# First norm of a diffusion trunk: token sums taken with tokens on partitions, and x loaded in eight pieces

### Which function is being tuned?

```python
def rmsnorm(x, g):
    xf = x.astype(jnp.float32)
    y = xf * lax.rsqrt(jnp.mean(xf * xf, axis=-1, keepdims=True) + EPS)
    return (y * g.astype(jnp.float32)).astype(x.dtype)
...
        sh1, sc1, g1, sh2, sc2, g2 = ada_mod(c[:, None, :], ada_w[l], ada_b[l])
...
        hn_lat = rmsnorm(h, norm1_g[l]) * (1.0 + sc1) + sh1
        hn_ctx = rmsnorm(hc, norm1_g[l]) * (1.0 + sc1c) + sh1c
        mix_ctx, mix_lat = token_mixers(hn_ctx, hn_lat, w_in[l], mla_q_norm[l], mla_kv_norm[l], mla_w_uq[l],
```

### What does the change do?

- **Loads:** x comes in eight pieces of two tiles (16 DMAs on SP ahead of the modulation blocks, where there were 8), each with its own semaphore.
- **Squares of odd tiles** no longer go to DVE. PE takes them where they lie: for each of the six groups of 128 tokens it makes the group's squares the stationary operand and a single column of ones the moving one, and adds the result, one number a token, into one column of `i_px`. That is six fp32 matmuls with one moving column for each odd tile. ACT may write the next odd square only when PE has taken the last one (`sq_mm`).
- **Squares of even tiles** are still added by DVE (8 instructions instead of 16). PE takes their sum in the same way at the end, six more such matmuls.
- **Root and reciprocal** are taken on [128, 6], tokens on partitions, instead of [128, 768].
- **Spread:** DVE multiplies the identity matrix by each of the six columns; PE multiplies ones by each of these six diagonals (128 moving columns, fp32); ACT copies the 512 and 256 columns out of PSUM into `rstd`. DVE's `normed(0)` and PE's first products wait for those copies.
- PE runs the spread ahead of the first `ada_block`, and DVE waits for the constants (the identity among them) ahead of the reciprocal.

```diff
-                for n in range(4):
-                    at = slice(4 * n, 4 * n + 4)
+                for n in range(HB):
+                    at = slice(2 * n, 2 * n + 2)
...
                 for k in range(KT):
-                    if k % 4 == 0:
-                        act.wait_ge(x_ld[k // 4], 32)
+                    if k % 2 == 0:
+                        act.wait_ge(x_ld[k // 2], 32)
                     if k >= 2:
-                        act.wait_ge(acc_ok, k - 1)
+                        act.wait_ge(sq_mm if k % 2 else acc_ok, k // 2)
                     nc.scalar.activation(st[k % 2][:, :], x32(k), ACT.Square).then_inc(sq_ok, 1)
                 act.wait_ge(ss_mm, 1)
-                nc.scalar.activation(rstd[:, 0:SEQ], px[:, 0, :], ACT.Sqrt, bias=eps[:, 0:1],
-                                     scale=1.0 / DM).then_inc(rt, 1)
-                nc.scalar.activation(rstd[:, SEQ:TOK], px[:, 1, 0:CTX], ACT.Sqrt, bias=eps[:, 0:1],
-                                     scale=1.0 / DM).then_inc(rt, 1)
-                act.wait_ge(acc_ok, KT)
+                nc.scalar.activation(rcol[:, :], px[:, 0, 0:KEYT], ACT.Sqrt, bias=eps[:, 0:1], scale=1.0 / DM).then_inc(rt, 1)
+                act.wait_ge(sp_mm, 1)
+                nc.scalar.activation(rstd[:, 0:SEQ], px[:, 1, :], ACT.Copy).then_inc(rc, 1)
+                nc.scalar.activation(rstd[:, SEQ:TOK], px[:, 2, 0:CTX], ACT.Copy).then_inc(rc, 1)
...
-                for k in range(KT):
+                for k in range(0, KT, 2):
                     dve.wait_ge(sq_ok, k + 1)
...
-                        dve.wait_ge(acc_ok, k)
-                        nc.vector.tensor_tensor(ssum, ssum, st[k % 2][:, :], ALU.add).then_inc(acc_ok, 1)
+                        dve.wait_ge(acc_ok, k // 2)
+                        nc.vector.tensor_tensor(ssum, ssum, st[0][:, :], ALU.add).then_inc(acc_ok, 1)
+                dve.wait_ge(c_ld, 128)
                 dve.wait_ge(rt, 1)
-                nc.vector.reciprocal(rstd[:, 0:SEQ], rstd[:, 0:SEQ]).then_inc(rs, 1)
-                dve.wait_ge(rt, 2)
-                nc.vector.reciprocal(rstd[:, SEQ:TOK], rstd[:, SEQ:TOK]).then_inc(rs, 1)
-                dve.wait_ge(rs, 2)
+                nc.vector.reciprocal(rcol[:, :], rcol[:, :]).then_inc(rs, 1)
+                dve.wait_ge(rs, 1)
+                for t in range(KEYT):
+                    nc.vector.tensor_scalar(st[0][:, t * P:(t + 1) * P], ident2[:, :], rcol[:, t:t + 1], None, ALU.mult).then_inc(dg, 1)
+                dve.wait_ge(rc, 2)
...
                 pe.wait_ge(const, 3)
-                pe.wait_ge(acc_ok, KT)
-                nc.tensor.matmul(px[:, 0, :], ones[:, :], ssum[:, 0:SEQ], start=True, stop=True)
-                nc.tensor.matmul(px[:, 1, 0:CTX], ones[:, :], ssum[:, SEQ:TOK], start=True, stop=True).then_inc(ss_mm, 1)
+
+                def column_sums(squares, first, last):
+                    for t in range(KEYT):
+                        mm = nc.tensor.matmul(px[:, 0, t:t + 1], squares[:, t * P:(t + 1) * P], ones[:, 0:1], start=(first and t == 0), stop=last,
+                                              skip_group_check=True)
+                    return mm
+                for k in range(1, KT, 2):
+                    pe.wait_ge(sq_ok, k + 1)
+                    column_sums(st[1], k == 1, False).then_inc(sq_mm, 1)
+                pe.wait_ge(acc_ok, HB)
+                column_sums(ssum, False, True).then_inc(ss_mm, 1)
+                for t in range(KEYT):
+                    pe.wait_ge(dg, t + 1)
+                    to = px[:, 1, t * P:(t + 1) * P] if t < QT else px[:, 2, (t - QT) * P:(t - QT + 1) * P]
+                    mm = nc.tensor.matmul(to, ones[:, :], st[0][:, t * P:(t + 1) * P], start=True, stop=True, skip_group_check=True)
+                mm.then_inc(sp_mm, 1)
                 pe.wait_ge(silu_ok, 1)
```

More of the change, by code:

```diff
@@ L205, in stage_front @@
         warm = sb("i_root_warm", [P, 1], F32, ctx)
+        rcol = sb("i_rstd_columns", [P, KEYT], F32, ctx)
         pt = [ps(f"i_ps{s}", [P, 1024], ctx) for s in range(2)]
@@ L222, in stage_front @@
         cc_ld = sem("n_cond_loaded")
-        x_ld = [sem(f"n_x_loaded{n}") for n in range(4)]
+        x_ld = [sem(f"n_x_loaded{n}") for n in range(HB)]
         blk_ld = [sem(f"n_ada_loaded{n}") for n in range(RING)]
@@ L229, in stage_front @@
         acc_ok = sem("n_square_summed")
+        sq_mm = sem("n_square_taken")
         ss_mm = sem("n_sum_ready")
@@ L232, in stage_front @@
         rs = sem("n_rstd_done")
+        dg = sem("n_rstd_diagonals")
+        sp_mm = sem("n_rstd_spread")
+        rc = sem("n_rstd_copied")
         ada_mm = sem("n_ada_half_done")
@@ L524, in _ @@
                 normed(0)
-                dve.wait_ge(c_ld, 128)
                 for j in range(KT):
@@ L628, in first_products @@
                 if k == 0:
-                    pe.wait_ge(rt, 2)
+                    pe.wait_ge(rc, 2)
                 for e, t in tuple(enumerate(ORDER))[part]:
```

### What does the profiler show before the change?

The page is one execution under the profiler, slowest core; times in us unless marked ns, Lnnn a source line. Parts: engine busy times, 40 slices in busy tenths (PEclk is TensorE's granted clock), DMA queues, the critical chain, the costliest instruction groups (busy, mean ns, idle before and its releaser), DMA issues.

```text
span 2642.6 us, 39421 instructions
## 1 busy us (share of the span) xinstructions
PE 2555.6 (97%) x15252; PEld 2172.8 (82%) x15252; DVE 1588.7 (60%) x1822; ACT 934.9 (35%) x1235; POOL 211.4 (8%) x264
## 2 busy tenths in 40 slices
PE   4999999999999998999999999999999999999997
PEld 3788888888656445888899999999999988888886
DVE  5534544574364276335888888888888853333345
ACT  3222112232324334224455555555555542222222
POOL 1000000000105245000000000000000010000000
PEclk9999999999999999999999999999999999999999
DMA  9855555685325543533323223322322362324223
GB/s 367 320 215 209 214 209 194 255 312 214 130 43 112 128 102 116 199 121 113 134 83 137 110 111 119 127 108 110 139 107 111 123 231 97 133 98 142 92 94 107
DMA packets 112360, 402.07 MB, mean 152 GB/s; under 512 B 23696, under 2 KB 41152, under 8 KB 81528
## 3 DMA queue, kind: packets, MB, share of 16 engines
q1 hardware_dynamic: 82608, 295.39, 32.3%
q0 software_dynamic: 15680, 88.28, 8.9%
q10 hardware_dynamic: 14000, 17.44, 1.8%
HBM read 362.81 MB, written 37.47 MB: 151 GB/s over the span
## 4 chain that ended last, share of the span: by engine, by line
PE 56%; DVE 2%; DMA 1%; ACT 1%; issue 0%; POOL 0%; DVEq 0%; ACTq 0%
PE f_ps L2764 25%; PE f_late_ps L2821 13%; PE f_ps L2821 10%; PE f_first_ps L2821 7%; DMA f_raw<-in_w_down 0%; DVE h L2730 0%; PE f_late_ps L2788 0%; PE f_ps L2775 0%; DVE f_lo L2406 0%; DVE x_lo L2582 0%; DVE f_lo L2486 0%; DVE h L2576 0%; PE f_first_ps L2840 0%; DVE f_c L2531 0%; DMA f_raw<-in_w_up 0%
## 5 line engine op out<-in xcount | busy, mean ns | idle before, releaser
L2764 PE MATMUL f_ps<-f_u_hi,f_hi 128*128 128x512 f32 x671 | 262.9, 392 | 1.5 <-DVE f_lo L2406 1.3
L2764 PE MATMUL f_ps<-f_u_hi,f_lo 128*128 128x512 f32 x671 | 262.7, 392 | 0.0
L2764 PE MATMUL f_ps<-f_u_lo,f_hi 128*128 128x512 f32 x671 | 262.5, 391 | 0.0
L2509 DVE SCALAR_TENSOR_TENSOR h<-f_ps,mod,h 128x512 f32<-128x512 f32 (+1 forms) x76 | 57.1, 751 | 316.4 <-PE f_ps L2764 316.3
L619 PE MATMUL i_ps<-hn_hi,i_hi 128*128 128x512 f32 x608 | 240.5, 395 | 0.0
L619 PE MATMUL i_ps<-hn_hi,i_lo 128*128 128x512 f32 x608 | 239.7, 394 | 0.0
L619 PE MATMUL i_ps<-hn_lo,i_hi 128*128 128x512 f32 x608 | 238.5, 392 | 0.0
L2160 ACT ACTIVATE f_hi<-f_raw 128x1408 fp32r<-128x1408 f32 (+1 forms) x82 | 123.0, 1500 | 295.1 <-PE f_ps L2764 275.9
L2486 DVE TENSOR_TENSOR f_lo<-f_s,f_hi 128x1024 fp32r<-128x1024 f32 x160 | 195.5, 1222 | 42.3 <-ACT f_hi L2190 42.3
L493 DVE TENSOR_TENSOR i_lo<-i_raw,i_hi 128x2048 fp32r<-128x2048 f32 x38 | 87.0, 2291 | 218.3 <-ACT i_hi L357 218.3
L2190 ACT ACTIVATE f_hi<-f_s 128x1024 fp32r<-128x1024 f32 x160 | 168.6, 1054 | 81.5 <-PE f_late_ps L2821 36.4
(11 more groups left out here) (419 smaller groups left out, 6729.3 us busy)
## 6 DMA issues: line engine op xcount, KB each, us to landing
f_raw<-in_w_up SPq DMA_DIRECT2D x88, 1024.0 KB, 5.1
i_ring<-in_ada_rest POOLq DMA_DIRECT2D x64, 1024.0 KB, 5.2
f_raw<-in_w_down SPq DMA_DIRECT2D x64, 704.0 KB, 4.1
i_raw<-in_w_in SPq DMA_DIRECT2D x38, 1024.0 KB, 4.9
i_ring<-in_ada_first SPq DMA_DIRECT2D x32, 1024.0 KB, 7.5
f_raw<-in_w_out SPq DMA_DIRECT2D x16, 1024.0 KB, 4.9
u_spill<-f_u SPq DMA_DIRECT2D x44, 256.0 KB, 2.1
f_u_raw<-u_spill POOLq DMA_DIRECT2D x44, 256.0 KB, 5.3
```

What stands on the lines that cost most here:

```text
L2509: nc.vector.scalar_tensor_tensor(ht, pt[s][:, :], mod[:, bass.ds(group * KT + m, 1), 0:1].rearrange("p a b -> p (a b)"), ht, ALU.mult, ALU ...
L2764: mm = nc.tensor.matmul(pt[s][:, :], m[:, k, :], v(k, slice(0, SEQ)), start=(k == 0 and n == 0), stop=(k == len(ks) - 1 and n == 2))
```

### How fast was the old version?

| what | us |
| --- | --- |
| median of 3 runs (2645.66 to 2647.63) | 2646.42 |
| the profiled execution | 2644.22 |
| its span, first to last instruction | 2642.6 |
| PE busy in the span | 2555.6 (97%) |
| first product (L634) starts at | 47.69 |

### What did the forecast say?

PE, full behind the first product, bounds the kernel, so its start sets the time. Sums plus 8.3 us, root and spread minus 0.7, then PE's queue: plus 8.3, taken as 8.5, on 2646.4 gives 2654.9 us; range 2643.5 to 2659.0.

### What happened to the run time?

New time over old: 1.0022, so close to no change.

The changed kernel is slower. Median of 12 runs 2652.59 us (2648.97 to 2654.75), against 2646.11 us for 12 runs of the kernel before beside them: plus 6.5 us, a ratio of 1.0022 with a 95% interval of 1.0014 to 1.0029 (3.7 to 7.7 us). Run once more, in another set of runs, it had 2651.42 against 2646.81, a ratio of 1.0015 (1.0006 to 1.0024). The forecast was 2654.9 us, in a range of 2643.5 to 2659.0.

The account below looks back on a forecast made before the run.

Parts of the forecast that it names:

- The clock: PE's one-column rounds while x lands: 1.2 GHz (half clock) for all of them, chance 0.80.
- rivals 1 and 2: PE's rounds: clock up at once, 2642.3 us, chance 0.07; clock up at about 20 us, 2644.1 us, chance 0.08.
- rivals 3 and 4: PE's rounds: load alone binds, 2640.2 us, chance 0.03; weight loads do not overlap, plus 35 us or more, chance 0.02.
- The ring: Odd square, PE's round, next odd square on one stage tile: 3.9 us a turn, sums at 41.3, plus 8.3 us.
- the prediction's own signs of being wrong: At the squares of x: the prediction is wrong if ACT waits for DMA between squares.
- Root and spread: From the sums to `normed(0)`: 5.1 us at half clock, minus 0.7 us.
- PE's queue: First `ada_block` stands behind the spread and takes 2.9 us; first product at 56.0, plus 8.3 us.
- The total: Whole kernel: 8.5 us added to the median of 2646.4 gives 2654.9 us.
- One to one: Behind the first product: the kernel's time moves with that product's start, one to one.

Follow-up runs that it names:

- wide experiment: Changed kernel plus two unused 512-column fp32 matmuls on PE ahead of the first odd round and behind each odd round: 2651.78 us, ratio 1.0017.
- two odd stage tiles: Changed kernel with a second stage tile, so odd squares alternate between two: 2646.39 us, ratio 1.0001 to the kernel before.
- one-column extra matmuls: Changed kernel with eight unused one-column matmuls in place of each pair of wide extra ones: 2670.99 us, ratio 1.0096 to the kernel before.
- all adds on DVE: Changed kernel with all 16 squares added by DVE and PE taking only their sum: 2645.59 us, ratio 0.9993 to the kernel before.
- the pieces with wide matmuls: Kernel before with x in eight pieces and 15 unused 512-column matmuls on PE, root and reciprocals on 768 columns: 2646.77 us, ratio 1.0000.

### Why was the prediction right, and where it was off?

**The clock.** Right, and it was the point on which the sign hung: the rounds ran at half clock throughout, as the earlier trace rows had it, and rivals 1 and 2 did not come. Nor did rivals 3 and 4: the ring bound, and records started 0.213 us apart, not 0.6. Had the clock been up, a turn would have been about 1.40 + 0.93 = 2.3 us by the wide experiment's rounds and this kernel's idle time (an estimate; no run shows it).

**The ring.** Right in kind: waits of ACT for PE from the second pair on, 10.2 us in total. Its size was a little too large. A turn was put at 3.9 us and took 3.65: starts are 0.213 us apart and not 0.22, and the square with both handovers takes 0.93 and not 1.08. The first round was put at 8.8 and started at 8.44. Against that, the sum left out that the third pair of tiles would be late (ACT waited 2.85 us for it at 14.86), which made one turn 4.42. One of the prediction's own signs of being wrong thus came true in part: up to 17 us ACT waited for DMA between squares as well (1.60, 2.85 and 0.50 us), and only from the fourth round on for PE alone. Together the sums came at 40.03 instead of 41.3.

**Root and spread.** Put at 5.1 us from the sums to the first normed tile, measured 4.85.

**PE's queue.** The first block did stand behind the spread and on the path. I gave it 2.9 us for a clock that rises within it; it took 1.93 in the profiled execution and 2.31 in the second, both at or near full clock. What fixes the moment of the rise is not shown: behind the same spread of 2.93 us the block took 2.01 us with two odd stage tiles, 2.49 with one-column extra matmuls and 3.53 with all adds on DVE, where only one round stood ahead. 1.93 was the short end of that. As a single step it is the term of the sum that was mis-sized most, by 1.0 us. From the first modulation on, DVE was the limit as worked out: 3.9 us to the next, without an idle time ahead of it, then 2.57.

**The total.** The first product came 5.8 us later, where the sum had 8.3 (I took 8.5): of the 2.5 between them 1.3 are the ring's, 1.0 the block's and 0.2 the steps from the sums to the block and DVE's to the second modulation. The median moved by 6.5 and 4.6 us in two sets of runs. The time lay within the range and the sign was right; the middle was 2 us too high. The range was wide, 15.5 us, and took in gains of up to 3 us as well, so it is the profile's waits and records, and not the time alone, that bear the mechanism out.

**One to one.** This step held only on average. Behind the first product the profiles agree to 0.1 us in PE's busy time over the next 658 us, but the heads and the tail move by some us from kernel to kernel. Two places in the tail can be named. At its second norm PE waits for DVE, and in some profiles its clock is at half for some us behind that wait. Some 900 us on, at a matmul on `f_u_hi`, PE waits for DVE once more. The kernel before (first) and the pieces with wide matmuls (second), PE's rows at both places:

```profile
1230.18 0.70 PE L2827 MATMUL f_pn<-f_c,ones 128*128 128x256 f32 x2 [3.18 <-DVE f_c L2527]
2147.28 0.50 PE L2764 MATMUL f_ps<-f_u_hi,f_hi 128*128 128x512 f32 x1 [1.33 <-DVE f_lo L2406]
```

```profile
1224.29 1.22 PE L2832 MATMUL f_pn<-f_c,ones 128*128 128x256 f32 x2 [4.31 <-DVE f_c L2532]
2144.49 0.50 PE L2769 MATMUL f_ps<-f_u_hi,f_hi 128*128 128x512 f32 x1 [2.59 <-DVE f_lo L2411]
```

and the windows behind the first place:

```profile
1230.00:1240.00 10.00, 9.82 (x80) 9.77 (x81) 8.02 (x18) 4.17 (x9) 0.54 (x1) 1.00 0.30 123
```

```profile
1224.00:1236.00 12.00, 11.71 (x83) 11.53 (x84) 8.47 (x19) 4.32 (x9) 0.54 (x1) 0.86 0.27 104
```

There the same 80-odd matmuls take about 2 us more. The mean clock was below 1.00 at this place in the profiles of all kernels but the one before. The stretches add up like this (us, from the profiles):

| from the first product | before | changed | 8 pieces + wide extra matmuls |
| --- | --- | --- | --- |
| to PE's row at the second norm | 1182.5 | 1180.4 | 1180.2 |
| from there to the row on `f_u_hi` | 917.1 | 918.7 | 920.2 |
| from there to the end | 495.3 | 494.8 | 496.5 |
| sum | 2594.9 | 2593.8 | 2596.9 |

So the heads give back about 2 us ahead of the second norm, and the tail takes 1.6 to 3.1 of it again; in the changed kernel's profile the two left 4.7 of the 5.8 us, in its second profile 6.3 of 5.6. Whether a shift of the front by a few us decides this, or chance does, is open; no experiment was made on it. It is a reason to tell these kernels apart by the first product, and not by the median, below 3 us.

### What carries over to other kernels?

Ahead of moving work to an idle engine, ask whether it then stands in series with what feeds it: one stage tile made a ring of 0.93 + 2.72 us out of two steps that fit side by side, and a second tile gave 5.5 of the 7.8 us back; the rest is the price of the work on PE itself. A TensorE that has only one-column matmuls to do ran at 1.2 GHz here for as long as it was watched, so their price is to be taken from half-clock rows. Where small PE steps stand on the path, wide matmuls in PE's idle time ahead of them can pay for themselves (here about 3 of the 4.3 us by which the kernel with the narrow root, the eight pieces and all adds on DVE beats the one before; with the wide root the median showed no gain).

### What did the runs show of the hardware?

- An fp32 matmul with one moving column and a fresh 128x128 stationary operand takes two records, whose starts are 0.213 us apart at half clock (12 in 2.56 us) and about 0.105 at full (12 in 1.40, with the end).
- With PE busy on such matmuls for 47.13 of 48 us, every record stayed at the half-clock level (342 to 372 ns); with pairs of 512-column matmuls between the rounds, the second round took 1.62 us instead of 2.72 and the third 1.40.
- Behind the same spread of 2.93 us, the same modulation block took between 1.93 and 3.53 us in five profiles, so the moment at which the clock rises differs between kernels and between runs of one (1.93 and 2.31).
- Loading x in eight pieces instead of four landed the last one 0.8 us later, and the first, of half the size, sooner: ACT starts squares at 7.29 where it started at 9.82 (6.72 in the changed kernel).
